# Strassen products for four more projections of a two-layer decoder trunk, with the weight sums on VectorE

### What does this kernel compute?

```python
def mixer_layer(h, ...):
    xn = rmsnorm(h, p['norm1_w'])
    proj = xn @ p['w_in']
    u, z, xbc, dt, q, k, v, g, gates = jnp.split(proj, split_at, axis=-1)
    ...                                   # y_a: S5 branch, y_ssd: SSD scan, y_c: retention branch
    yf = y_ssd * silu(z)                  # then a group RMSNorm (4 groups of 256 channels)
    y_b = (yf * rsqrt(mean(yf * yf) + EPS) * p['ssd_norm_w']) @ p['w_ssd_out']
    gate = sigmoid(gates.reshape(bsz, L, 3, D_MODEL))
    merged = gate[:, :, 0] * y_a + gate[:, :, 1] * y_b + gate[:, :, 2] * y_c
    h = h + merged @ p['w_out']
    hn = rmsnorm(h, p['norm2_w'])
    h = h + jnp.square(relu(hn @ p['w_mlp_up'])) @ p['w_mlp_down']
```

### What does the change do?

The units z, gate1, ssdo and wo of both layers become four Strassen chunks each, by one function `fast_chunk` that the MLP now calls too. VectorE forms the first two weight sums and GpSimd the other two, as in the MLP. VectorE (in z, M1 too) folds the products into SBUF, and the tanh or the merge that follows reads SBUF in pairs of blocks. The token sums of xn are formed once by GpSimd after u; those of the normalised SSD output, of the merged branches and of the MLP's input by VectorE. The SSD norm's roots are spread by four matmuls inside gate1 in place of GpSimd's broadcasts. For room in SBUF some tables go: the rotary tables of k (ScalarE scales k instead), two thirds of the causal mask (the mask is now applied by one multiply and one copy), and the table that expands heads to rows, in whose place 16 matmuls of 64 rows stand for eight of 128. Constants are loaded once and not once a layer. The core of the diff:

```diff
+FAST = [{"z", "gate1", "ssdo", "wo"}, {"z", "gate1", "ssdo", "wo"}]
+SUMS_ON_DVE = {"z", "gate1", "ssdo", "wo", "mlp"}
+NOT_DRAINED = {"ssdo"}
...
+                def fast_chunk(key, rhs, ts, opens=True, closes=True, alone=True, before=None):
+                    lyr, name, c = key
+                    n, c = CHUNK[key], c % RING
+                    place = sums[:, n % 2, :, :, :]
+                    t1, t2, t4, t3 = ts
+                    operands = {M1: (quad(c, 0, 0), token_quad(rhs, 0, 0)), M2: (quad(c, 0, 1), token_quad(rhs, 1, 0)),
+                                M6: (place[:, 1, :, :], t2), M5: (place[:, 0, :, :], t1),
+                                M7: (quad(c, 1, 0), t3), M4: (quad(c, 1, 1), t4),
+                                M3: (place[:, 2, :, :], token_quad(rhs, 1, 1))}
+                    chunk_landed(pe, key)
+                    for i, (left, right) in operands.items():
+                        if opens and i in OPENS_BANK:
+                            use_ended(pe, BANK_BEFORE[key][PRODUCT_PLACE[i][0]])
+                        if i == M6:
+                            pe.wait_ge(s2_ready, n + 1)
+                        elif i == M7:
+                            pe.wait_ge(s3_ready, n + 1)
+                        elif i == M3:
+                            pe.wait_ge(s4_ready, n + 1)
+                        for k in range(4):
+                            if before:
+                                before(i, k)
+                            mm = pe.matmul(product(i), left[:, k, :], right[:, k, :],
+                                           start=opens and k == 0 and (alone or i in OPENS_BANK),
+                                           stop=closes and k == 3 and (alone or i in CLOSES_BANK))
+                        if i == M3:
+                            mm.then_inc(chunk_done, 1)
+                        elif closes and i in (M1, M6, M7):
+                            mm.then_inc(products, 1)
...
                     for b in range(NB):
-                        mm = pe.matmul(o[:, 96 + 17 * b:96 + 17 * b + 17], expand[0:HEADS, b, :], dts[:, DT_RHS, 0:17],
-                                       start=True, stop=True)
+                        for h2 in range(2):
+                            hd = 2 * b + h2
+                            mm = pe.matmul(o[64 * h2:64 * h2 + 64, 96 + 17 * b:96 + 17 * b + 17],
+                                           ident[0:HEADS, hd:hd + 1].to_broadcast([HEADS, HEAD_DIM]), dts[:, DT_RHS, 0:17],
+                                           start=True, stop=True)
                     close_fill(mm, "sc")
...
-                    unit("gate1", xn, before=lambda b: group_means("sn") if b == 5 else None)
-                    unit("ssdo", xc[:, :, 0:TOK], ready="ssd_norm")
-                    unit("wo", m_, ready="merged")
+                    def root_rows():
+                        layer_wait(pe, lyr, "roots", 2)
+                        for hh in range(4):
+                            o = open_fill(f"sr{hh}")
+                            close_fill(pe.matmul(o[:, 0:TOK], ident[:, 32 * hh:32 * hh + 1].to_broadcast([P, P]), roots,
+                                                 start=True, stop=True), f"sr{hh}")
+                    def in_gate1(c):
+                        def before(i, k):
+                            if c == 1 and i == M7 and k == 0:
+                                group_means("sn")
+                            elif c == 2 and i == M7 and k == 0:
+                                root_rows()
+                        return before
+                    for c in range(RING):
+                        fast_chunk((lyr, "gate1", c), xn, tokens(t_x), before=in_gate1(c))
+                    def first_ssdo(i, k):
+                        if i == M1:
+                            drained(pe, f"sr{k}")
+                        elif i == M6 and k % 2 == 0:
+                            layer_wait(pe, lyr, "t_xc_ready", k // 2 + 1)
+                    for c in range(RING):
+                        fast_chunk((lyr, "ssdo", c), xc[:, 0:NB, 0:TOK], tokens(t_xc), before=first_ssdo if c == 0 else None)
+                    def first_wo(i, k):
+                        if i == M1:
+                            layer_wait(pe, lyr, "merged", k + 1)
+                        elif i == M6 and k % 2 == 0:
+                            layer_wait(pe, lyr, "t_m_ready", k // 2 + 1)
+                    for c in range(RING):
+                        fast_chunk((lyr, "wo", c), m_, tokens(t_m), before=first_wo if c == 0 else None)
...
+                def weight_sums(key):
+                    n, c, place = CHUNK[key], key[2] % RING, sums[:, CHUNK[key] % 2, :, :, :]
+                    chunk_landed(dve, key)
                     if n >= 2:
-                        layer_wait(dve, lyr, "chunk_done", n - 1)
-                    else:
-                        dve.wait_ge(proj_filled, block_at(lyr, "ssdo") + 8)
-                    place = sums[:, n % 2, :, :, :]
-                    V.tensor_tensor(place[:, 0, :, :], quad(n % RING, 1, 0), quad(n % RING, 1, 1), ALU.add)\
-                        .then_inc(s["s12_ready"], 1)
-                    layer_wait(dve, lyr, "s12_ready", 2 * n + 1)
-                    V.tensor_tensor(place[:, 1, :, :], place[:, 0, :, :], quad(n % RING, 0, 0), ALU.subtract)\
-                        .then_inc(s["s12_ready"], 1)
+                        dve.wait_ge(chunk_done, n - 1)
+                    if n >= 1:
+                        dve.wait_ge(s2_ready, n)
+                    V.tensor_tensor(place[:, 0, :, :], quad(c, 1, 0), quad(c, 1, 1), ALU.add).then_inc(s1_ready, 1)
+                    dve.wait_ge(s1_ready, n + 1)
+                    V.tensor_tensor(place[:, 1, :, :], place[:, 0, :, :], quad(c, 0, 0), ALU.subtract).then_inc(s2_ready, 1)
...
+                def fold_first(q, at):
+                    low, mid, high, middle = parts(at)
+                    dve.wait_ge(m1_kept, q + 1)
+                    dve.wait_ge(products, 3 * q + 2)
+                    V.tensor_tensor(two_of(low, low.offset - HALF, 3 * HALF), wide_half(low), product_pair(1), ALU.add)\
+                        .then_inc(combined, 1)
+                def fold_middle(q, at):
+                    low, mid, high, middle = parts(at)
+                    dve.wait_ge(combined, 3 * q + 1)
+                    dve.wait_ge(products, 3 * q + 3)
+                    chain.link(V.tensor_tensor(middle, wide_half(high), product_pair(2), ALU.add))
+                    V.tensor_tensor(high, mid, product(M5), ALU.add).then_inc(combined, 1)
+                def fold_last(q, n, at):
+                    low, mid, high, middle = parts(at)
+                    dve.wait_ge(combined, 3 * q + 2)
+                    dve.wait_ge(chunk_done, n + 1)
+                    V.tensor_tensor(middle, middle, product_pair(3), ALU.add).then_inc(combined, 1)
...
+                    fold_first(*gate1(0))
+                    ssd_pair_sum(0)
+                    ssd_pair_sum(1)
+                    fold_middle(*gate1(0))
+                    ssd_pair_sum(2)
+                    ssd_pair_sum(3)
+                    fold_last(gate1(0)[0], CHUNK[lyr, "gate1", 0], gate1(0)[1])
+                    weight_sums((lyr, "gate1", 2))
+                    combine(gate1(1)[0], CHUNK[lyr, "gate1", 1], gate1(1)[1])
                     drained(dve, "sn")
                     V.reciprocal(roots, roots).then_inc(s["roots"], 1)
+                    weight_sums((lyr, "gate1", 3))
+                    fold_first(*gate1(2))
+                    fold_middle(*gate1(2))
+                    ssd_normalise(0)
+                    fold_last(gate1(2)[0], CHUNK[lyr, "gate1", 2], gate1(2)[1])
+                    weight_sums((lyr, "ssdo", 0))
+                    ssd_normalise(1)
+                    fold_first(*gate1(3))
+                    drained(dve, "sr1")
+                    token_sums(xc[:, :, 0:TOK], t_xc, 0, s["t_xc_ready"])
+                    fold_middle(*gate1(3))
+                    ssd_normalise(2)
+                    ssd_normalise(3)
+                    fold_last(gate1(3)[0], CHUNK[lyr, "gate1", 3], gate1(3)[1])
+                    drained(dve, "sr3")
+                    token_sums(xc[:, :, 0:TOK], t_xc, 1, s["t_xc_ready"])
+                    weight_sums((lyr, "ssdo", 1))
+                    dve.wait_ge(s["gates_m"], PER_LAYER["gates_m"] * lyr + 16)
+                    for c in range(RING):
+                        q, at = GROUP[lyr, "ssdo", c], O_U + PAIR * c
+                        fold_first(q, at)
+                        if c < 2:
+                            merge_gate2(2 * c)
+                        fold_middle(q, at)
+                        if c < 2:
+                            merge_gate2(2 * c + 1)
+                        fold_last(q, CHUNK[lyr, "ssdo", c], at)
+                        if c < 2:
+                            weight_sums((lyr, "ssdo", c + 2))
```

(102 more changed lines are left out.)

402 lines of the change are left out of this document (197 added, 205 removed).

### Where does the old version spend its time?

The page is one execution under the profiler, slowest core; times in us unless marked ns, Lnnn a source line. Parts: engine busy times, 40 slices in busy tenths (PEclk is TensorE's granted clock), DMA queues, the critical chain, the costliest instruction groups (busy, mean ns, idle before and its releaser), DMA issues.

```text
span 1514.3 us, 23934 instructions
## 1 busy us (share of the span) xinstructions
PE 1483.1 (98%) x9302; PEld 1320.1 (87%) x9302; DVE 924.7 (61%) x2519; ACT 457.8 (30%) x1176; POOL 423.6 (28%) x456
## 2 busy tenths in 40 slices
PE   9999999999999999899999999999999999999997
PEld 7888888888778899799998888888887888999997
DVE  3968984595675246688536549618847742564434
ACT  2114444642343122210011352444524421222001
POOL 0002820021220026365420047000213200376642
PEclk9999999999999999899999999999999999999999
DMA  9533423496476459344464434234954844555541
GB/s 269 159 112 112 142 84 112 114 288 209 131 217 208 143 170 209 112 140 165 150 214 142 131 118 142 89 106 136 321 166 133 257 158 158 157 168 167 167 168 57
DMA packets 294453, 242.28 MB, mean 160 GB/s; under 512 B 31966, under 2 KB 292942, under 8 KB 293982
## 3 DMA queue, kind: packets, MB, share of 16 engines
q1 hardware_dynamic: 209392, 200.46, 42.0%
q10 hardware_dynamic: 84948, 40.29, 9.9%
HBM read 219.87 MB, written 21.12 MB: 159 GB/s over the span
## 4 chain that ended last, share of the span: by engine, by line
PE 80%; DVE 14%; ACT 2%; ACTq 1%; issue 1%; DMA 1%; POOL 0%; DVEq 0%
PE psum L629 46%; PE psum L957 24%; PE psum L653 2%; ACT arena L998 2%; PE psum L708 1%; PE psum L710 1%; DVE arena L1767 1%; PE psum L597 1%; PE psum L707 1%; DVE arena L1849 1%; PE psum L873 1%; DVE arena L1718 1%; DVE arena L1650 1%; DVE arena L1639 1%; PE psum L691 1%
## 5 line engine op out<-in xcount | busy, mean ns | idle before, releaser
L629 PE MATMUL psum<-arena 128*128 128x264 f32 x3840 | 872.9, 387 | 2.0 <-ACT arena L998 2.0
L629 PEld LDWEIGHTS psum<-arena 128*128 128x128 f32 x3840 | 725.9, 190 | 134.8 <-ACT arena L998 3.3
L957 PE MATMUL psum<-arena 128*128 128x132 f32 x3584 | 409.1, 276 | 0.2 <-ACT arena L998 0.2
L957 PEld LDWEIGHTS psum<-arena 128*128 128x128 f32 x3584 | 408.0, 190 | 0.5 <-issue 0.3
L998 ACT ACTIVATE arena<-psum 128x264 f32<-128x264 f32 (+13 forms) x532 | 202.2, 403 | 542.3 <-PE psum L629 260.6
L2279 POOL TENSOR_TENSOR arena<-arena 128x512 f32<-128x512 f32 x64 | 110.8, 1731 | 276.1 <-DVE arena L1665 276.1
L998 ACT ACTIVATE arena<-arena 128x128 f32<-128x128 f32 (+2 forms) x297 | 107.4, 436 | 112.1 <-DVE arena L2046 45.7
L2234 POOL PARTITION_BROADCAST arena<-arena x32 | 43.1, 1348 | 306.0 <-DMA arena<-sample_rows 204.5
L1849 DVE SCALAR_TENSOR_TENSOR arena<-arena 128x128 f32<-128x128 f32 x256 | 84.6, 402 | 21.5 <-ACT arena L998 19.7
L1665 DVE TENSOR_TENSOR arena<-arena 128x512 f32<-128x512 f32 x64 | 53.4, 835 | 51.8 <-PE psum L957 51.4
L2283 POOL TENSOR_TENSOR arena<-arena 128x512 f32<-128x512 f32 x64 | 83.6, 1306 | 0.0
(11 more groups left out here) (268 smaller groups left out, 1360.3 us busy)
## 6 DMA issues: line engine op xcount, KB each, us to landing
arena<-in_w_in SPq DMA_DIRECT2D x80, 1024.0 KB, 5.2
arena<-in_w_mlp_up SPq DMA_DIRECT2D x32, 1024.0 KB, 5.4
arena<-in_w_mlp_down SPq DMA_DIRECT2D x32, 1024.0 KB, 5.1
arena<-in_w_s_out SPq DMA_DIRECT2D x16, 1024.0 KB, 5.6
arena<-in_state_ret ACTq DMA_DIRECT2D x16, 512.0 KB, 7.3
out_new_ret_s<-arena ACTq DMA_DIRECT2D x16, 512.0 KB, 7.6
arena<-in_state_ssd ACTq DMA_DIRECT2D x16, 512.0 KB, 5.2
arena<-in_w_ret_out SPq DMA_DIRECT2D x8, 1024.0 KB, 5.2
```

The source lines that it names most:

```text
L629: mm = pe.matmul(banks[b % 4][:, 0:TOK], ring[:, c, k, (b % 2) * P:(b % 2) * P + P], rhs[:, k, :], start=(k == 0), stop=(k == 7))
L957: mm = pe.matmul(product(i), left[:, k, :], right[:, k, :], start=opens and k == 0 and (up or i in OPENS_BANK), stop=closes and k == 3 and ...
```

### What were the times without the change?

| | before |
|---|---|
| time, median of 3 runs | 1514.72 us (1514.64 to 1515.04) |
| the profiled execution's own time / its span | 1516.13 / 1514.3 us |
| TensorE matmul busy | 1483.1 us (98%), 9302 instructions |
| VectorE busy | 924.7 us (61%) |
| ScalarE busy | 457.8 us (30%) |
| GpSimd busy | 423.6 us (28%) |
| chain that ended last | TensorE 80%, VectorE 14%, ScalarE 2% |
| direct units (L629) / Strassen products (L957), busy | 872.9 / 409.1 us |
| longest wait of TensorE in all | 7.1 us, once, at L581 |

### Faster or slower?

New time over old: 1.0069, so slower.

The changed kernel took 1524.22 us (median of 5 runs, 1521.7 to 1528.89), the kernel before beside it 1514.64 us: a ratio of 1.0069, with a 95% interval of 1.0049 to 1.009. The title names VectorE for the weight sums; of a chunk's four sums VectorE forms two and GpSimd the other two, and those two turn out to matter.

A forecast was written before the change was run, and what follows sets the result against it. TensorE, busy for 98% of the span, was taken to bound the kernel. About 26 us saved, less 5.5 us of additions and 7 to 11 us of waits, was said to leave 11 to 13 us: 1502 us, range 1490 to 1512.

The forecast's parts named there:

- 5.5 us of additions: Extra TensorE work in both layers: root spreading 1.8 us a layer and head expansion 1 us a layer, together about 5.5 us.
- 5.5 us of waits in each of two layers: New TensorE waits per layer: 2 us at gate1 to ssdo, 2.5 us at ssdo to wo, 1 us elsewhere.
- the 7 us: Lower end of the 7 to 11 us that the prediction's sum subtracted for new waits.
- VectorE's load in a chunk: Per chunk, two weight sums of 0.84 us and about four folds at 0.44 us: some 3.4 of 6.4 us.
- The two hand-overs: Gate1 to ssdo and ssdo to wo: fold, merge and token sums now follow each other, 2 and 2.5 us per layer.
- TensorE's saving: Each Strassen unit saves 3.1 to 3.3 us of TensorE against a direct unit; eight units about 26 us.
- The roots by TensorE: Spreading the roots by four matmuls of 264 columns, eight instructions of 0.224 us, adds 1.8 us a layer to TensorE.
- The head expansion: Its 16 small instructions of 1.93 us double; partly overlapped, this adds 1 us a layer to TensorE.
- z, where the prediction saw slack: The z unit has slack; as a Strassen unit it saves 3.1 to 3.3 us of TensorE.
- The way to be slower: VectorE lags throughout gate1 and ssdo, chunks wait for banks or weight sums: 2 us in 32 chunks, about 1558 us; slower 0.07.

### Why was the prediction wrong?

The prediction was 1502 us, 12.7 us faster; the kernel took 1524.22 us, 0.7% slower, and outside the range of 1490 to 1512. Its sum also does not come out of its own terms: 26 us saved, less 5.5 us of additions, less 5.5 us of waits in each of two layers is 9.5 us, 1505 us; the 7 us that it gives as the least for the waits has no working.

- **The main cause.** GpSimd forms two of the four weight sums of each chunk, and these stop VectorE's operations that read two inputs from SBUF, until the sum is done. In the SSD out projection of the first layer six of the sixteen merges (the 128 x 528 operations that join gates and branches) took 1.45 to 1.78 us where they take 0.70 alone, 5.8 us more in all, and TensorE waited for the fold behind them. With those GpSimd sums left out in this one unit the kernel took 1509.21 us, 15.0 us less than with the change and 0.34% faster than before; with GpSimd writing constants there instead it took 1507.74 us; with its sums left out in gate1, SSD out and the last projection 1503.46 us. These three kernels leave work out: they price the hold-up and are not for use. The Trainium skill, page SBUF — State Buffer, section Who interferes with whom, says that a VectorE instruction with two SBUF inputs contends with a GpSimd instruction that reads SBUF and not with one that only writes it; the traces agree: 0.71 us beside fills, up to 1.78 us beside sums.
- **The step that failed: VectorE's load in a chunk, and the waits worked out from it.** The prediction gave VectorE two weight sums of 0.84 us and four folds of 0.44 us in a chunk, 3.4 of 6.4 us, and concluded that this "alone fits". It then set 5.5 us of new waits for a layer: 2 us from gate1 to SSD out, 2.5 from SSD out to the last projection, 1 elsewhere. The merges and token sums were named as sharing the engine but stood in no load, and the hold-up by GpSimd was put at nothing.
- **What the runs showed in its place.** VectorE was busy 23.8 of 26.0 us in SSD out even without GpSimd's sums, about 5.9 us a chunk. That still fits: 224 matmul instructions ran in 25.95 us. But it leaves 2.2 us for a hold-up of 5.8. With the sums the stretch from gate1 to the MLP's first chunk has 8.6 and 8.9 us of waits in the two layers. The two hand-overs waited less than forecast (0.9 and 1.5 us); the waits inside gate1 and SSD out, where 1 us was set, came to 6.2 and 6.6 us. A stretch at a lower clock comes on top: behind the longest wait, 3.73 us, 54 matmul instructions took 8.90 us in the first layer and 7.78 in the second, where 6.2 is the normal pace. From SSD out's first product to the last projection's first it took 34.8 and 33.6 us, against 28.5 before and 26.2 without GpSimd's sums; from gate1 to the MLP 95.5 and 94.7, against 90.0 before, and 84.8 without the sums of all three units.
- **TensorE's saving: right.** It was put at 26 us for eight units, less additions of 5.5 us. TensorE's busy time fell by 17.5 us, with its slow stretches counted in (the two rows above are 4.3 us of them), and a Strassen unit ran at the predicted pace (218 of its 224 instructions in 25.07 us).
- **The roots by TensorE: right,** 1.94 us a layer where 1.8 were forecast. The head expansion was wrong in sign: forecast 1 us longer a layer, measured 0.8 us shorter.
- **A stage that the prediction did not look at.** GpSimd's new token sums of xn fall into the first layer's S5 preparation on VectorE. Its products of 128 x 512 took up to 1.80 us in place of 0.69, and TensorE waited 6.4 us where it had waited 2.1: 4.3 us lost. With those sums moved behind the S5 scan this wait fell back to 2.13 us, but the kernel took 1536.5 us, mainly because there they met another stretch of VectorE's work; TensorE waited 2.90 us, and behind that its granted clock was 0.50 for some 20 us.
- **z, where the prediction saw slack: half right.** It gave 2.4 us a layer where 3.1 to 3.3 were forecast; the small transposes behind it then waited 1.1 us in place of 0.2, which is about the difference.
- **The way to be slower, as the prediction gave it,** was the one that came: VectorE lags in gate1 and SSD out, and chunks wait for their banks. It got a chance of 0.07. Nothing had been read for what VectorE and GpSimd do to each other, though the trace of before has it. In the first layer's MLP one of VectorE's weight sums took 1.69 us in place of 0.69 beside a GpSimd token sum that ran until 588.01 us; the mean of 0.835 us that the prediction used for such a sum already holds cases like it:

```profile
586.88 1.69 DVE L1668 TENSOR_TENSOR arena<-arena 128x512 f32<-128x512 f32 x1
...
586.16 1.85 POOL L2292 TENSOR_TENSOR arena<-arena 128x528 f32<-128x528 f32 x1
```

- **Another order did not help.** With the same work of VectorE in one other order the kernel took 1526.63 us; the wait only moved to the last projection. With SSD out as a direct unit again it took 1514.81 us, level with the kernel before: that unit's loss was as large as the loss of the whole change.

What stays open: how the 15 us divide between the waits and the lower clock, since no run separated them. An estimate from the rows: in SSD out waits of 0.64 and 3.73 us went in each layer, 8.7 us in all, and the two slow rows cost 4.3 us over the normal pace.

### What carries over to other kernels?

Before giving VectorE or GpSimd more work, lay their timelines over each other. A VectorE operation with both inputs in SBUF that starts during a GpSimd operation that reads SBUF ended here 0.57 us behind it (merges of 0.70 us alone); one that started first was not held, and GpSimd's was. Operations with an input in PSUM, or beside a GpSimd fill, took only their own time. Where an engine paces a ring of banks, put all its work there into its load, these hold-ups too, and look at every stage that the new GpSimd work falls into, not only at the one that is changed. A TensorE wait of some microseconds can cost more than itself, by the clock behind it: read the granted clock in the windows behind each long wait.

### What did the runs show that was not expected?

- 32 matmul instructions with 64 output rows took 1.11 us, where 16 with 128 output rows and the same 17 columns took 1.93 us; twice as many, and less time.
- GpSimd's sum of 128 x 512 lengthens too when a VectorE operation gets in ahead of it: the fourth sum took 1.27 to 1.30 us in most places and 1.73 to 1.75 us beside the merges of SSD out.
- Two SBUF inputs are not the only case. In the kernel before, a VectorE multiply by a constant with one SBUF input (128 x 80, L1554) took 0.20 us alone and 1.20 us at 592.47, during a GpSimd sum that ended at 593.61.
- After a wait of 2.90 us the granted clock stayed at 0.50 for the whole of a stage of small matmuls (72 columns, 961 to 981 us), and came back in the large ones that followed; after 3.73 us, ahead of the 132-column products of SSD out, the window of 520 to 527 us shows 0.61 and the next 1.00.
